# Layer-norm hand-overs in an eight-core encoder step: four held units in passes of 512, 256 and 256 columns, six split slots, fourteen landing slots, and Sqrt in place of pow

## The chip, the cores and the metric

The kernel runs on the 8 cores of one Trainium2 chip. All cores run the same program; five of them hold real data (four with 128 own tokens of the prompt and the 384 before them, one with the 64 sample tokens), the rest hold zeros, and nothing passes between cores. The metric is the device time in microseconds (us) of the slowest core. The program was executed twice for the time before: median 536.53 us (536.45 to 536.61).

## The reference, cut to what matters

```python
def layer_norm(x, g, b):
    mu = mean(x); var = mean(square(x - mu))
    return (x - mu) * rsqrt(var + 1e-5) * g + b

for i in range(2):                       # layer 0: SSD mixer, layer 1: chunked gating MLP
    if i == 0:
        mix = ssd_mixer(x, ...)          # x @ w_in, causal conv, scan, gate, grouped rms, @ w_out (2048 x 1024)
    else:
        h = gelu(x @ w_in + b_in); u, v = split(h)
        mix = (u * spatial(layer_norm(v))) @ w_out          # 2048 x 1024
    x = layer_norm(ALPHA * x + mix, ln1_g[i], ln1_b[i])      # norms 0 and 2
    x = layer_norm(ALPHA * x + square(relu(x @ w1)) @ w2,    # w1 1024 x 4096, w2 4096 x 1024
                   ln2_g[i], ln2_b[i])                       # norms 1 and 3
```

All is float32. The width is 1024, and each core keeps 128 tokens from the first norm on.

## The kernel before, in words

**Units.** All large weights come as one stream of 240 units of 128 x 1024 float32 (512 KB each), in the order of use: 48 for the SSD input (0 to 47), 16 for its output (48 to 63), 64 for the first feed-forward (64 to 127), 16 for v (128 to 143), 16 for u (144 to 159), 16 for the gating output (160 to 175) and 64 for the last feed-forward (176 to 239). Each unit is landed by a DMA of SyncE (SP) in a slot of a ring, rounded by ScalarE to a high part (`weight_hi`, line 884, tile wh), and the rest is formed by VectorE (`weight_lo`, line 1088, wl <- wraw minus wh). TensorE then takes three products in each unit: high x high, low x high, high x low ("hh lh hl", `tokens_unit`, line 551), each over 1024 output columns in two matmuls of 512. A unit of the later stages is thus six matmuls.

**Slots.** Landing slots: RAWS = 16, and EXTRA = 7 more (`wider`), which lie where the SSD inputs lay. They can be filled only when unit 47 is done: SP waits for `unit_done` at 48 before it issues unit WIDER = U_OUT + RAWS + 1 = 65 (the first in a wider slot), with the token copy of x just ahead of it. From there on unit u waits until the rest of unit u - 23 is formed. Split slots: SLOTS = 5 pairs of wh and wl; `weight_hi` of unit u waits until unit u - 5 is done by TensorE. LEAD = 4 tells how many units ahead of TensorE the programs of ScalarE and VectorE write their splits.

**The order of work.** Each engine has one instruction list, written by hand; engines meet by semaphores only. An engine that waits holds all that is behind it in its list.

**The sums before each norm.** `last_units` keeps back the last HELD = 3 units of each of the four sums (output of the SSD, feed-forward, gating output, feed-forward): first the three units' products for columns 0 to 511, then for columns 512 to 1023. So VectorE can take the first half (line 1307, residual; line 1309, `bn_stats`) while TensorE does the second. Then `layer_norm` in VectorE's list: residual and `bn_stats` of the second half, `bn_aggr` (1311), variance plus epsilon (1313), GpSimd's pow (line 445, in `invert_deviation`), the centring (1320), and xn in pieces (1330). TensorE fills its wait with `norm_rows`: four matmuls that spread gain and shift over the partitions and ten that only keep it busy (line 743), and then turns xn by transposes (line 762), which ScalarE rounds (1019) and VectorE finishes (1337, 1344). For norms 0, 1 and 2 VectorE's list has the rests of two units beyond the sum (`weights.upto(last + 2)`) ahead of the norm. Norm 3 writes the output by two DMAs (line 318).

Of the kernel before, what the change touches and what calls it, by code (L numbers as in the profile page):

```python
# [71 lines left out]

def rest_split(S, u):
    return S["w_lo"], u + 1


class Semaphores:
    NAMES = """x_in0 x_in1 x_in2 x_in3 x_in4 x_in5 x_in6 x_in7 x_hi x_lo wdt_in wdt_hi wdt_lo
        params_in heads_in h0_in0 h0_in1 first_hi first_lo w_hi w_lo unit_done half_done consts ws_in ws_masked
# [19 lines left out]
class Memory:  # L99
    def __init__(self, nc, ctx):  # L100
# [40 lines left out]
        self.minus_half = put("minus_half", [P, 1])  # L141
# [133 lines left out]
def sync_program(sp, m, A):  # L275
# [40 lines left out]
    for h in range(2):  # L316
        sp.wait_ge(S["xn_ready"], 3 * len(CHUNKS) + h + 1)
        sp.dma_start(A["y"][:, bank_cols(h)], m.xn[:, bank_cols(h)]).then_inc(S["y_out"], 16)
    sp.wait_ge(S["y_out"], 2 * 16)
# [6 lines left out]
def pool_program(pool, m, A):  # L326
# [5 lines left out]
    pool.memset(m.minus_half[:, :], -0.5).then_inc(S["consts"], 1)  # L332
    pool.memset(m.raw[:, :, 0:HALO], 0.0).then_inc(S["raw_zero"], 1)
    pool.wait_ge(S["consts"], 5)
# [7 lines left out]
    pool.wait_ge(S["consts"], 8)  # L342
# [92 lines left out]
    invert_rms(GROUPS - 2)  # L435
    final_state(GROUPS - 1)
# [5 lines left out]
    def invert_deviation(n):  # L442

        pool.wait_ge(S["ln_shifted"], n + 1)
        pool.tensor_tensor(m.rstd[:, :], m.dev[:, :], m.minus_half[:, :], ALU.pow).then_inc(S["ln_rstd"], 1)  # L445

    invert_deviation(0)

# [4 lines left out]
    invert_deviation(1)  # L453
# [4 lines left out]
    invert_deviation(2)  # L458
    invert_deviation(3)


def tensor_program(pe, m, A):
# [119 lines left out]
    def last_units(u0, kn, tile, bank):  # L582

        for h in range(2):
            for k in range(kn - HELD, kn):
                i = tile(k)
                last = tokens_unit(u0 + k, k, kn, m.kh[:, i], m.kl[:, i], bank, (h,))
                if h == 1:
                    unit_done(last)
                elif k == kn - 1:  # L590
                    last.then_inc(S["half_done"], 1)
# [6 lines left out]
    pe.wait_ge(S["consts"], 8)  # L598
# [47 lines left out]
    def turn_group(g):  # L646

        a = m.act[:, g % 2]
        pe.wait_ge(S["silu_done"], 4 * g + 3)
        wait(pe, S["cbm_ready"], g)  # L650
        wait(pe, S["x_evac"], 2 * g)
        wait(pe, S["yt_lo"], 2 * (g - 1))
        for half in range(2):
            for c in (2 * half, 2 * half + 1):
                for j in range(2):
                    at = (c % 2) * GW + j * P
                    last = pe.transpose(m.ps[:, 2 + half, at:at + P], a[:, 1 + j, c * P:(c + 1) * P], m.ident[:, :])  # L657
            last.then_inc(S["x_turned"], 1)
        wait(pe, S["btok_ready"], g)
        for c in range(NCH):  # L660
            last = pe.transpose(m.ps[:, 4, c * P:(c + 1) * P], a[:, 0, c * P:(c + 1) * P], m.ident[:, :])
        last.then_inc(S["b_turned"], 1)
        pe.wait_ge(S["mv_ready"], g + 1)
        if g == 0:
            pe.wait_ge(S["consts"], 9)
# [71 lines left out]
    out_units(range(7, 16 - HELD))  # L737
    pe.wait_ge(S["yt_lo"], 16)
    last_units(U_OUT, 16, lambda k: k, 0)
# [5 lines left out]
    def norm_rows(n, warm):  # L745

        first = R_NORM + 4 * n
        for h in range(2):
            last = row(2 + h, first + h)
        last.then_inc(S["norm_gain"], 1)  # L750
        for h in range(2):
            last = row((6 if n else 4) + h, first + 2 + h)
        last.then_inc(S["norm_shift"], 1)
        for _ in range(warm):
            row(0 if n else 6, first)
# [20 lines left out]
    def ffn(layer, u0):  # L776
        n = 2 * layer
        norm_rows(n, WARM_NORM)
        for b, (kind, c) in enumerate(FFN_BLOCKS):
# [10 lines left out]
            else:  # L790
                for k in range(KT):
                    t = 8 * layer + 2 * c + k // 4 + 1
                    i = 8 * (c % 2) + k
                    if c < 3 or k < KT - HELD:
                        unit_done(tokens_unit(u0 + 8 * b + k, 8 * c + k, 32, m.kh[:, i], m.kl[:, i], 4,
                                              hi_ready=(S["hid_hi"], t), lo_ready=(S["hid_lo"], t)))
                    if c == 2 and k == MID:
                        turn_hidden(layer, 3)
                if c == 3:
                    last_units(u0 + 8 * b - 8 * c, 32, lambda k: k % 16, 4)  # L800
# [9 lines left out]
    norm_rows(1, WARM_NORM - 2)  # L810
    spread_bias(0, R_BIAS + 4)
# [54 lines left out]
    for k in range(16):  # L866
# [3 lines left out]
        if k < 16 - HELD:  # L870
            unit_done(tokens_unit(U_CMO + k, k, 16, m.kh[:, k], m.kl[:, k], 4, hi_ready=(S["uv_hi"], t), lo_ready=(S["uv_lo"], t)))
    last_units(U_CMO, 16, lambda k: k, 4)
# [4 lines left out]
def scalar_program(act, m, A):  # L877
# [136 lines left out]

    def round_normed(n, last):
        weights.upto(last + LEAD)
# [38 lines left out]

    round_normed(0, U_FFN0 - 1)
# [13 lines left out]
    for h in range(2):  # L1070
# [5 lines left out]
        round_uv(h)  # L1076
    round_normed(2, U_FFN1 - 1)
    ffn(1, U_FFN1)
    weights.upto(UNITS - 1)


def vector_program(dve, m, A):
# [3 lines left out]
    def weight_lo(u):  # L1086
        dve.wait_ge(S["w_hi"], u + 1)
# [157 lines left out]
    dve.wait_ge(S["consts"], 8)  # L1245
# [47 lines left out]
    def layer_norm(n, last, bank):  # L1293
# [7 lines left out]
        for h in range(2):  # L1301
            at = bank_cols(h)
            if h == 0:
                dve.wait_ge(S["half_done"], n + 1)
            else:
                dve.wait_ge(S["unit_done"], last + 1)
            stt(m.r[:, at], x[:, at], ALPHA, m.ps[:, bank + h, :], ALU.mult, ALU.add).then_inc(S["res_ready"], 1)
            dve.wait_ge(S["res_ready"], 2 * n + h + 1)
            dve.bn_stats(m.st[:, h], m.r[:, at]).then_inc(S["stats"], 1)
        dve.wait_ge(S["stats"], 2 * n + 2)  # L1310
        dve.bn_aggr(m.mv2[:, :], m.st[:, 0:2].rearrange("p a b -> p (a b)")).then_inc(S["stats_aggr"], 1)
        dve.wait_ge(S["stats_aggr"], n + 1)
        ts(m.dev[:, :], m.mv2[:, 1:2], EPS, None, ALU.add).then_inc(S["ln_shifted"], 1)  # L1313
# [3 lines left out]
        def centre(h):  # L1317

            at = bank_cols(h)
            stt(m.r[:, at], m.r[:, at], m.mv2[:, 0:1], gain[:, h], ALU.subtract, ALU.mult).then_inc(S["ln_scaled"], 1)  # L1320

        def finish(a, b):

            h = a * P // BANK
            at = slice(a * P, b * P)
            dve.wait_ge(S["ln_scaled"], 2 * n + h + 1)
            if a == 0:
                dve.wait_ge(S["norm_shift"], n + 1)
                dve.wait_ge(S["ln_rstd"], n + 1)
            stt(m.xn[:, at], m.r[:, at], m.rstd[:, :], shift[:, h, a * P - h * BANK:b * P - h * BANK], ALU.mult, ALU.add  # L1330
                ).then_inc(S["xn_ready"], 1)
# [14 lines left out]
        centre(0)  # L1346
        if n == 3:
            finish(0, KT // 2)
            centre(1)
            finish(KT // 2, KT)  # L1350
            return
        finish(*CHUNKS[0])
        finish(*CHUNKS[1])
        finish(*CHUNKS[2])
        centre(1)
        finish(*CHUNKS[3])
        rest_first_two()
        finish(*CHUNKS[4])
# [212 lines left out]
```

## Time and profile before

| what | value |
|---|---|
| median of 2 executions | 536.53 us |
| the profiled execution's own time | 536.41 us |
| its span (core 5, the slowest; the other cores 532.6 to 533.6) | 534.4 us |
| TensorE busy | 518.6 us (97%) |
| VectorE busy | 468.5 us (88%) |
| ScalarE busy | 372.6 us (70%) |
| GpSimd busy | 101.2 us (19%) |
| granted TensorE clock, mean of each core | 0.996 to 0.999 |
| moved by DMA | 133.18 MB |

The span is the time from the first to the last instruction of the slowest core; the execution's time is 2.0 us more. Busy shares are means over stages with different limits, so each stage has to be read by itself: to about 228 us the SSD input, to 254 us its output, to 350 us the first feed-forward, to 431 us the gating layer, to 527 us the last feed-forward, and then the last norm and the output.

### The profile page before, as it was taken

To read this page: it belongs to the slowest core of one execution; us is meant where nothing else is said; L and a number is where in the kernel's file an instruction comes from. 1 tells how busy PE (TensorE), PEld (TensorE's weight loads), DVE (VectorE), ACT (ScalarE), POOL (GpSimd) and SP (SyncE) were. 2 spreads that over 40 slices of the span, in tenths; PEclk is the share of its full clock that TensorE was granted. 3 is DMA by queue.
4 is the path that set the end of the run, shared out by engine and by line. 5 is a ranking of instruction groups with operands and counts; after the bars stand their busy time and mean duration, and the time that the engine had idled before them with its cause. 6 is when DMAs were issued, how large, how long until landed. Compare 5 with 4: busy or idle time off the path is not lost.

```text
span 534.4 us, 7417 instructions; the slowest of 8 cores (532.6 to 534.4 us)
## 1 busy us (share of the span) xinstructions
PE 518.6 (97%) x2576; PEld 433.4 (81%) x2576; DVE 468.5 (88%) x666; ACT 372.6 (70%) x493; POOL 101.2 (19%) x144
## 2 busy tenths in 40 slices
PE   7999999999999999899999999999999999999995
PEld 5778989898989898877788888878778878888884
DVE  4598969797979797999999898989999989989895
ACT  5495656565656565776498889839767739988880
POOL 1074643434343434220010000000100000000000
PEclk9999999999999999999999999999999999999998
DMA  8899844444444444189999999999999999999961
GB/s 244 201 329 332 312 118 121 136 126 131 121 136 121 137 126 131 51 245 326 335 327 322 337 344 312 338 335 319 322 334 315 330 337 343 319 332 337 324 224 39
DMA packets 38468, 133.18 MB, mean 249 GB/s; under 512 B 5232, under 2 KB 5488, under 8 KB 38368
## 3 DMA queue, kind: packets, MB, share of 16 engines
q1 hardware_dynamic: 37552, 130.04, 76.0%
q0 software_dynamic: 880, 2.67, 1.8%
q8 instruction: 21, 0.34, 0.3%
q14 instruction: 15, 0.12, 0.1%
HBM read 130.55 MB, written 2.15 MB: 248 GB/s over the span
## 4 chain that ended last, share of the span: by engine, by line
PE 77%; DVE 15%; DMA 3%; issue 2%; SPq 2%; POOL 1%; ACT 0%; DVEq 0%; ACTq 0%; POOLq 0%
PE ps L551 41%; PE ps L480 19%; DVE wl L1088 8%; PE ps L533 3%; DMA mask<-mask 3%; PE ps L517 2%; PE ps L680 2%; DVE acc L1132 2%; PE ps L773 1%; PE ps L743 1%; PE ps L657 1%; PE ps L693 1%; POOL mv L395 1%; PE ps L831 1%; SPq L290 1%
## 5 line engine op out<-in xcount | busy, mean ns | idle before, releaser
L1088 DVE TENSOR_TENSOR wl<-wraw,wh 128x1024 fp32r<-128x1024 f32 x183 | 218.4, 1231 | 7.7 <-ACT wh L884 4.5
L884 ACT ACTIVATE wh<-wraw 128x1024 fp32r<-128x1024 f32 x183 | 189.2, 1065 | 27.4 <-PE ps L551 25.9
L480 PE MATMUL ps<-xs,wh 128*128 128x512 f32 x384 | 94.0, 393 | 1.3 <-DVE xs L1099 1.3
L480 PEld LDWEIGHTS ps<-xs,wh 128*128 128x128 f32 x384 | 70.9, 188 | 16.7 <-DVE xs L1099 1.8
L1088 DVE TENSOR_TENSOR wl<-wider,wh 128x1024 fp32r<-128x1024 f32 x56 | 66.0, 1220 | 3.9 <-ACT wh L884 2.2
L1132 DVE SCALAR_TENSOR_TENSOR acc<-raw,conv_w,acc 128x512 f32<-128x512 f32 (+1 forms) x96 | 62.9, 655 | 3.0 <-ACT acc L914 0.4
L884 ACT ACTIVATE wh<-wider 128x1024 fp32r<-128x1024 f32 x56 | 57.0, 1064 | 10.4 <-PE ps L551 10.4
L551 PE MATMUL ps<-wl,kh 128*128 128x512 f32 x192 | 61.7, 391 | 1.9 <-DVE wl L1088 1.9
L551 PE MATMUL ps<-wh,kh 128*128 128x512 f32 x192 | 62.0, 393 | 0.0
L551 PE MATMUL ps<-wh,kl 128*128 128x512 f32 x192 | 61.3, 389 | 0.0
L551 PE MATMUL ps<-wh,nh 128*128 128x512 f32 x192 | 60.3, 397 | 0.6 <-ACT nh L1019 0.6
L551 PE MATMUL ps<-wl,nh 128*128 128x512 f32 x192 | 59.7, 392 | 0.0
L551 PE MATMUL ps<-wh,nl 128*128 128x512 f32 x192 | 59.0, 391 | 0.0
L480 PE MATMUL ps<-xs,wl 128*128 128x512 f32 x192 | 48.6, 389 | 0.0
L551 PEld LDWEIGHTS ps<-wl,kh 128*128 128x128 f32 x192 | 35.9, 188 | 10.7 <-DVE wl L1088 3.3
L445 POOL TENSOR_TENSOR rstd<-dev,minus_half 128x1 f32<-128x1 f32 x4 | 2.2, 553 | 222.2 <-DVE dev L1313 222.2
L551 PEld LDWEIGHTS ps<-wl,nh 128*128 128x128 f32 x192 | 35.8, 188 | 8.5 <-DVE wl L1088 1.1
L551 PEld LDWEIGHTS ps<-wh,kl 128*128 128x128 f32 x192 | 36.0, 188 | 7.6
L480 PEld LDWEIGHTS ps<-xs,wl 128*128 128x128 f32 x192 | 36.0, 188 | 7.5
L551 PEld LDWEIGHTS ps<-wh,nl 128*128 128x128 f32 x192 | 35.8, 188 | 7.6
L551 PEld LDWEIGHTS ps<-wh,kh 128*128 128x128 f32 x192 | 35.6, 188 | 7.0
L551 PEld LDWEIGHTS ps<-wh,nh 128*128 128x128 f32 x192 | 34.9, 188 | 7.5 <-issue 1.1
(170 smaller groups left out, 658.8 us busy)
## 6 DMA issues: line engine op xcount, KB each, us to landing
wraw<-wstream SPq DMA_DIRECT2D x184, 512.0 KB, 18.4
wider<-wstream SPq DMA_DIRECT2D x56, 512.0 KB, 19.0
xr<-x SPq DMA_DIRECT2D x8, 256.0 KB, 6.4
h<-ssm_in POOLq DMA_DIRECT2D x8, 128.0 KB, 3.8
out_ssm_out<-hf POOLq DMA_DIRECT2D x8, 128.0 KB, 4.2
xtok<-x_tok SPq DMA_DIRECT2D x1, 512.0 KB, 6.8
wst<-w_spatial SPq DMA_DIRECT2D x1, 512.0 KB, 12.9
out_v_rows<-v POOLq DMA_DIRECT2D x1, 512.0 KB, 8.0
```

The costliest lines, as they stand in the source:

```text
L290: sp.dma_start(m.xr[:, k], A["x"][k]).then_inc(S["x_in%d" % k], 16)
L395: last = pool.tensor_scalar(m.mv[:, part, e], m.upto[:, :], da[:, h:h + 1], None, ALU.mult)
L480: return mm(m.ps[:, b, :], w[:, s, k * P:(k + 1) * P], x[:, k, :], start=first, stop=last)
L517: last = mm(m.ps[:, b, 0:2 * CT].rearrange("p (a t) -> p a t", a=2), w[:, u % SLOTS, at], m.xs[:, :, k, T - CT:T], start=(k, n) == (0, 0), ...
L533: last = mm(m.ps[:, b, 0:GW], own(x, 4 * half + i), w[:, u % SLOTS, i * GW:(i + 1) * GW], start=(half, n, i) == (0, 0, 0), stop=(half, n, ...
L551: last = mm(m.ps[:, bank + h, :], x, w[:, s, bank_cols(h)], start=k == 0 and part == "hh" and not add, stop=k == kn - 1 and part == "hl")
L657: last = pe.transpose(m.ps[:, 2 + half, at:at + P], a[:, 1 + j, c * P:(c + 1) * P], m.ident[:, :])
L680: mm(m.ps[:, 6, 0:GW], m.btok[:, c], m.xw[:, c], start=c == 0, stop=c == NCH - 2)
L693: last = mm(m.ps[:, 7, e * HD:(e + 1) * HD], m.dec[:, e], m.xdt[:, e * HD:(e + 1) * HD], start=True, stop=True)
L884: f(m.wh[:, u % SLOTS], m.wraw[slot_of(u)], ACT.Copy).then_inc(S["w_hi"], 1)
L1088: tt(m.wl[:, u % SLOTS], m.wraw[slot_of(u)], m.wh[:, u % SLOTS], ALU.subtract).then_inc(S["w_lo"], 1)
L1132: stt(a, r[:, t0 + k:T + k], w[:, k:k + 1], a, ALU.mult, ALU.add).then_inc(S["conv_tap"], 1)
```

## The change

- RAWS goes from 16 to 14 and SLOTS from 5 to 6 (the same memory); LEAD stays 4. WIDER becomes 63.
- Four units are held at each sum, not three. They run in three passes: columns 0 to 511, 512 to 767, 768 to 1023. The last pass accumulates in a bank of its own (`apart_bank`), and VectorE adds it to the residual with one `tensor_tensor` of 256 columns.
- `bn_stats` runs on four pieces of 256 columns; the centring is cut in up to three pieces.
- The deviation is ScalarE's Sqrt (with epsilon as its bias) and the inverse VectorE's `reciprocal`; GpSimd's pow goes from the four norms. Two `load_root` calls put the Sqrt table in ahead of norms 0 and 2.
- The rests of units 65, 129 and 177 are formed by GpSimd, with a semaphore of their own.
- Seven matmuls, not ten, keep TensorE busy in a norm. The output leaves by three DMAs.

```diff
-RAWS = 16
+RAWS = 14
-SLOTS = 5
-LEAD = SLOTS - 1
+SLOTS = 6
+LEAD = 4
-WARM_START, WARM_NORM = 14, 10
-HELD = 3
+WARM_START, WARM_NORM = 14, 7
+def held(n):
+    return 4
+POOL_RESTS = (U_FFN0 + 1, U_V + 1, U_FFN1 + 1)
 def rest_split(S, u):
-    return S["w_lo"], u + 1
+    if u in POOL_RESTS:
+        return S["w_lo_pool"], POOL_RESTS.index(u) + 1
+    return S["w_lo"], u + 1 - sum(v < u for v in POOL_RESTS)
...
+LAST_PIECES = ((0, 4), (4, 6), (6, 8))
+def apart_bank(n):
+    return 1 if n else 6
...
+    def weight_lo(u):                                    # GpSimd
+        pool.wait_ge(S["w_hi"], u + 1)
+        pool.tensor_tensor(m.wl[:, u % SLOTS], m.wraw[slot_of(u)], m.wh[:, u % SLOTS], ALU.subtract).then_inc(S["w_lo_pool"], 1)
...
+        held_units = range(kn - held(n), kn)             # TensorE, last_units
+        for k in held_units:
+            last = tokens_unit(u0 + k, k, kn, m.kh[:, i], m.kl[:, i], bank, (0,))
+        last.then_inc(S["half_done"], 1)
+        for k in held_units:
+            for part in "hh lh hl".split():
+                last = columns(k, part, slice(BANK, BANK + GW), m.ps[:, bank + 1, 0:GW], False)
+        last.then_inc(S["half_done"], 1)
+        for k in held_units:
+            for part in "hh lh hl".split():
+                last = columns(k, part, slice(BANK + GW, UNIT), m.ps[:, apart_bank(n), 0:GW], True)
+            unit_done(last)
...
     def round_normed(n, last):                           # ScalarE
+        weights.upto(last + LEAD - 1)
+        deviation(n)
         weights.upto(last + LEAD)
...
+        residual(0)                                      # VectorE, layer_norm
+        statistics(0)
+        statistics(1)
+        residual(1)
+        statistics(2)
+        dve.wait_ge(S["unit_done"], last + 1)
+        tt(m.r[:, at], m.r[:, at], m.ps[:, apart_bank(n), 0:GW], ALU.add).then_inc(S["res_ready"], 1)
+        statistics(3)
...
-        centre(0)
+        centre(0, 4 if n == 3 else 2)
+        invert()
```

SP's list, from the parameter loads to the first wider slots (wraw and wider: landing slots; xtok: the token copy). Before:

```order
L287 DMA wraw<-wstream 128x1024 x2
L309 DMA rows_x<-rows 96x512 [waits x_lo]
L287 DMA wraw<-wstream 128x1024 x8
L287 DMA wraw<-wstream 128x1024 [waits w_lo] x49
L282 DMA xtok<-x_tok 128x1024 [waits unit_done]
L287 DMA wider<-wstream 128x1024 x7
```

And of the change:

```order
L304 DMA wraw<-wstream 128x1024 x2
L326 DMA rows_x<-rows 96x512 [waits x_lo]
L304 DMA wraw<-wstream 128x1024 x6
L304 DMA wraw<-wstream 128x1024 [waits w_lo] x49
L299 DMA xtok<-x_tok 128x1024 [waits unit_done]
L304 DMA wider<-wstream 128x1024 x7
```

Two units fewer stand ahead of the wait for `unit_done`: units 63 and 64 moved behind it.

VectorE's list from the last rests of the first sum to the first pieces of xn. Before:

```order
L1088 TENSOR_TENSOR wl<-wraw,wh 128x1024 x7
L1088 TENSOR_TENSOR wl<-wider,wh 128x1024
L1307 SCALAR_TENSOR_TENSOR r<-xtok,ps 128x512
L1309 BN_STATS st<-r 128x6
L1307 SCALAR_TENSOR_TENSOR r<-xtok,ps 128x512
L1309 BN_STATS st<-r 128x6
L1311 BN_AGGR mv_81<-st 128x2
L1313 TENSOR_SCALAR dev<-mv_81 128x1
L1320 SCALAR_TENSOR_TENSOR r<-r,mv_81,ps 128x512
L1330 SCALAR_TENSOR_TENSOR xn<-r,rstd,ps 128x128 x2
```

And of the change:

```order
L1143 TENSOR_TENSOR wl<-wraw,wh 128x1024 x5
L1143 TENSOR_TENSOR wl<-wider,wh 128x1024 x2
L1360 SCALAR_TENSOR_TENSOR r<-xtok,ps 128x512
L1365 BN_STATS st<-r 128x6 x2
L1360 SCALAR_TENSOR_TENSOR r<-xtok,ps 128x512
L1365 BN_STATS st<-r 128x6
L1374 TENSOR_TENSOR r<-r,ps 128x256
L1365 BN_STATS st<-r 128x6
L1378 BN_AGGR mv_81<-st 128x2
L1391 SCALAR_TENSOR_TENSOR r<-r,mv_81,ps 128x256
L1397 RECIPROCAL rstd<-dev 128x1
L1405 SCALAR_TENSOR_TENSOR xn<-r,rstd,ps 128x128 x2
```

One rest of eight is gone from it, and after the last matmul stand pieces of 256 columns in place of 512.

GpSimd's list from its last state output on, with its waits. Before:

```order
L440 DMA out_conv_tail<-tail 128x96 [waits tail_copied]
L445 TENSOR_TENSOR rstd<-dev,minus_half 128x1 [waits ln_shifted]
L451 AFFINE_SELECT wst<-wst 128x1024 [waits ws_in,unit_done]
L445 TENSOR_TENSOR rstd<-dev,minus_half 128x1 [waits ln_shifted]
L455 TENSOR_TENSOR vrstd<-dev,minus_half 128x1 [waits v_shifted]
L457 DMA out_v_rows<-v 64x2048 [waits v_ready]
L445 TENSOR_TENSOR rstd<-dev,minus_half 128x1 [waits ln_shifted] x2
```

And of the change:

```order
L465 DMA out_conv_tail<-tail 128x96 [waits tail_copied]
L459 TENSOR_TENSOR wl<-wider,wh 128x1024 [waits w_hi]
L470 AFFINE_SELECT wst<-wst 128x1024 [waits ws_in,unit_done]
L459 TENSOR_TENSOR wl<-wider,wh 128x1024 [waits w_hi]
L474 TENSOR_TENSOR vrstd<-dev,singles 128x1 [waits v_shifted]
L476 DMA out_v_rows<-v 64x2048 [waits v_ready]
```

Each rest on GpSimd waits for its own high part and for nothing of the norm.

## Rows read from the trace of the kernel before

**Rows 1.** The chain of waits, longest pieces: start us, us, what.
```profile
61.45 2.87 PE ps L533 x24
335.85 14.97 PE ps L551 x66
350.83 3.24 PE ps L743 x14
512.10 14.99 PE ps L551 x66
```
**Rows 2.** Busy time by stretch: stretch, length, engines, granted clock, DMA share, GB/s.
```profile
260.00:300.00 40.00, 40.00 (x184) 32.89 (x183) 38.31 (x37) 33.52 (x40) 1.65 (x1) 1.00 1.00 331
500.00:519.50 19.50, 19.50 (x93) 16.26 (x92) 17.24 (x18) 18.13 (x24) 0.00 (x0) 1.00 0.85 279
```
**Rows 3.** Timeline of SP: start us, us, engine line op tiles, count.
```profile
227.37 0.43 SPq L282 DMA_DIRECT2D xtok<-x_tok  x1
227.84 5.13 SPq L287 DMA_DIRECT2D wider<-wstream  x7
```
**Rows 4.** The tile wraw, its last two DMA issues (units 238, 239).
```profile
L287 SPq DMA_DIRECT2D wraw<-wstream x2: 782/920/1058, 498.8 to 499.9; - x2
DMA to landing us min/median/max: 19.6/19.7/19.8
```
**Rows 5.** Timeline of ScalarE, high part of unit 239, core 5; in brackets idle before.
```profile
520.37 1.06 ACT L884 ACTIVATE wh<-wraw 128x1024 fp32r<-128x1024 f32 x1 [0.30 <-PE ps L551]
```
**Rows 6.** The same row on core 7.
```profile
519.62 1.06 ACT L884 ACTIVATE wh<-wraw 128x1024 fp32r<-128x1024 f32 x1 [0.19 <-DMA wraw<-wstream]
```
**Rows 7.** Timeline of VectorE around norm 1.
```profile
339.70 9.47 DVE L1088 TENSOR_TENSOR wl<-wraw,wh 128x1024 fp32r<-128x1024 f32 x8
...
350.87 0.69 DVE L1307 SCALAR_TENSOR_TENSOR r<-xn,ps 128x512 f32<-128x512 f32 x1 [0.37 <-PE ps L551]
351.59 0.69 DVE L1309 BATCH_NORM_STATS2 st<-r 128x6 f32<-128x512 f32 x1
...
353.49 1.00 DVE L1330 SCALAR_TENSOR_TENSOR xn<-r,rstd,ps 128x128 f32<-128x128 f32 x3
...
355.57 0.42 DVE L1344 TENSOR_TENSOR nl<-ps,nh 128x256 fp32r<-128x256 f32 x1
```
**Rows 8.** Timeline of ScalarE ahead of norm 1, high part of unit 129.
```profile
346.85 1.06 ACT L884 ACTIVATE wh<-wraw 128x1024 fp32r<-128x1024 f32 x1 [0.30 <-PE ps L551]
```
**Rows 9.** Timeline of VectorE ahead of norm 0 (rests 58 to 64, then 65).
```profile
244.75 8.03 DVE L1088 TENSOR_TENSOR wl<-wraw,wh 128x1024 fp32r<-128x1024 f32 x7
252.70 1.21 DVE L1088 TENSOR_TENSOR wl<-wider,wh 128x1024 fp32r<-128x1024 f32 x1
```
**Rows 10.** Timeline of TensorE at norm 0.
```profile
251.70 0.50 PE L551 MATMUL ps<-wl,kh 128*128 128x512 f32 x1 [0.17 <-DVE wl L1088]
...
258.18 0.59 PE L762 MATMUL ps<-ident,xn 128*128 128x128 f32 x2 [0.69 <-DVE xn L1330]
```
**Rows 11.** Timeline of GpSimd during the SSD input, group 3.
```profile
116.69 1.97 POOL L365 TENSOR_TENSOR rows<-rows_x,rows 32x512 fp32r<-32x512 f32 x1
```
**Rows 12.** Timeline of VectorE, the same place, and line 1120 undisturbed.
```profile
116.30 1.21 DVE L1088 TENSOR_TENSOR wl<-wraw,wh 128x1024 fp32r<-128x1024 f32 x1
117.43 1.25 DVE L1120 TENSOR_TENSOR raw<-raw,halo 128x3 f32<-128x3 f32 x1
...
211.00 0.16 DVE L1120 TENSOR_TENSOR raw<-raw,halo 128x3 f32<-128x3 f32 x1
```
**Rows 13.** Busy time by stretch after the last matmul (granted clock: third from the end).
```profile
529.00:531.00 2.00, 0.00 (x0) 0.00 (x0) 1.88 (x3) 0.00 (x0) 0.55 (x1) 1.00 0.00 0
531.00:533.00 2.00, 0.00 (x0) 0.00 (x0) 0.88 (x2) 0.00 (x0) 0.00 (x0) 0.53 0.45 173
```
**Rows 14.** Timeline of VectorE, last instruction of norm 3.
```profile
531.17 0.75 DVE L1330 SCALAR_TENSOR_TENSOR xn<-r,rstd,ps 128x512 f32<-128x512 f32 x1
```
**Rows 15.** Groups by line: table loads.
```profile
L931 ACT ACT_TABLE_LOAD x8 | 10.3, 1283 | 0.1
```

More of the change, by code:

```diff
@@ L140, in __init__ @@
         self.after_r = put("after_r", [P, P], F32R)
-        self.minus_half = put("minus_half", [P, 1])
+        singles = put("singles", [P, 3])
+        self.minus_half, self.eps, self.spare = (singles[:, i:i + 1] for i in range(3))
         self.conv_w = put("conv_w", [P, TILES, TAPS + 1])
@@ L440, in pool_program @@
     pool.dma_start(A["conv_tail"], m.tail[:, :, :]).then_inc(S["tail_out"], 16)
[L442 to L447, printed above, removed]
+    weight_lo(U_FFN0 + 1)
     pool.wait_ge(S["unit_done"], U_FFN0 + 8)
@@ L580, in normed_units, with last_units, columns @@
             unit_done(part(k, "hh lh hl"))
[L582 to L591, printed above, removed]
+    def last_units(n, u0, kn, tile, bank):
+        def columns(k, part, at, out, first):
+            i, s, u = tile(k), (u0 + k) % SLOTS, u0 + k
+            if part == "hh":
+                pe.wait_ge(S["w_hi"], u + 1)
+            elif part == "hl":
+                pe.wait_ge(*rest_split(S, u))
+            x = m.kl[:, i] if part == "lh" else m.kh[:, i]
+            w = m.wl if part == "hl" else m.wh
+            return mm(out, x, w[:, s, at], start=first and k == kn - held(n) and part == "hh",
+                      stop=k == kn - 1 and part == "hl")
+        held_units = range(kn - held(n), kn)
+        for k in held_units:
+            i = tile(k)
+            last = tokens_unit(u0 + k, k, kn, m.kh[:, i], m.kl[:, i], bank, (0,))
[4 more added lines that the diff above has]
+        last.then_inc(S["half_done"], 1)
+        if n == 0:
+            pe.wait_ge(S["hf_ready"], GROUPS)
+        for k in held_units:
+            for part in "hh lh hl".split():
+                last = columns(k, part, slice(BANK + GW, UNIT), m.ps[:, apart_bank(n), 0:GW], True)
+            unit_done(last)
     def keep_warm(bank, n):
@@ L754, in norm_rows @@
         for _ in range(warm):
-            row(0 if n else 6, first)
+            row(0 if n else 7, first)
     def turn_normed(n, c):
@@ L1300, in layer_norm, with residual @@
             x = m.xn
-        for h in range(2):
+        def residual(h):
             at = bank_cols(h)
[L1303 to L1306, printed above, removed]
+            dve.wait_ge(S["half_done"], 2 * n + h + 1)
             stt(m.r[:, at], x[:, at], ALPHA, m.ps[:, bank + h, :], ALU.mult, ALU.add).then_inc(S["res_ready"], 1)
-            dve.wait_ge(S["res_ready"], 2 * n + h + 1)
-            dve.bn_stats(m.st[:, h], m.r[:, at]).then_inc(S["stats"], 1)
@@ L1331, in finish, with invert @@
+        def invert():
+            dve.wait_ge(S["ln_shifted"], n + 1)
+            dve.reciprocal(m.rstd[:, :], m.dev[:, :]).then_inc(S["ln_rstd"], 1)
+            dve.wait_ge(S["ln_rstd"], n + 1)
+            dve.wait_ge(S["norm_shift"], n + 1)
+        def finish(a, b, centred):
+            at = slice(a * P, b * P)
+            dve.wait_ge(S["ln_scaled"], 3 * n + centred)
+            stt(m.xn[:, at], m.r[:, at], m.rstd[:, :], within(shift, a, b), ALU.mult, ALU.add
                 ).then_inc(S["xn_ready"], 1)
```

95 lines of the change are left out of this document (55 added, 40 removed).

## The prediction, made before the kernel was run

> **What bounds the kernel now.** I read the chain of waits first, then the stretches with their DMA share, then the timelines of each engine at the four sums. The chain [rows 1] is nearly all TensorE: 66 matmuls of 512 columns in 14.97 us are 0.2268 us each, 1.36 us a unit of six. It is broken at each norm by the 14 spreading and filling matmuls, 3.24 us, in which VectorE makes xn. So a shorter norm should be worth its whole length, if nothing else arrives late.
>
> The second reading says that something will. From 228 us to the end of the weights the 16 DMA engines are full: share 1.00 at 331 GB/s [rows 2] (the first of six stretches of 40 us up to 500 us, all at 327 to 335). A unit of 0.524 MB at that rate takes 1.59 us, while TensorE takes 1.36 us, so the stream is slower than its user and lives on what was landed in advance. That advance is used up just at the end: unit 239 is issued at 499.9 us, lands 19.8 us later, at 519.7 [rows 4], and its high part starts at 520.37, because of TensorE [rows 5]: 0.7 us to spare on core 5. On core 7 the same instruction is released by the DMA itself [rows 6]. The reader is to see that the kernel is bound by matmuls for 500 us and is, at its last units, already level with its weight stream.
>
> **The change, part by part.**
>
> *Two landing slots fewer.* While the SSD input runs, the stream is held by full slots, so what is landed at 227 us is what the slots hold. At 227.37 SP passes the wait for unit 47 and issues the token copy and the first wider slots [rows 3], and the stream is full from there. Before, units up to 64 stand ahead of that point, after, up to 62. The wait itself depends on TensorE and does not move. Units 63 and 64 now go through the saturated stream too, so every later unit lands two units later, 2 x 1.59 = 3.2 us. Bounds: the last two landings are 518.4 and 519.7 [rows 4], 1.3 us apart, which gives 2.6; the 279 GB/s of the last stretch [rows 2] gives 3.8. I take 3.2, since the shift is set by the rate of the whole stream. Unit 239 then lands at 522.9.
>
> The row shows 331 GB/s a core with all cores streaming. The Trainium skill, HBM Reference, section Specifications (TRN2), says that the two cores of a pair share a domain and get about 358 GB/s each; by that figure a unit takes 1.46 us, the shift would be 2.9 us, and no tuning of slots would bring the stream back. The trace's rate is lower and decides.
>
> *The end of the last sum.* From the landing: high part 1.06 us [rows 5], rest 1.21 [rows 9], so the rest of unit 239 is there at 522.9 + 0.03 + 1.06 + 1.21 = 525.2. It is needed by the last matmul of the first pass (0.3 with its start); behind that stand the passes of 256 columns, 24 matmuls. Twenty-four of 256 columns took 2.87 us [rows 1], 0.1196 each. The last matmul ends at about 528.4, against 512.10 + 14.99 = 527.1 now [rows 1]: 1.3 us later. More held columns in later passes also mean that the last unit is wanted earlier before the end: 2.9 us, where three units of 512 took 9 x 0.2268 = 2.0.
>
> *The norm without its waits (1 and 2).* Now 3.24 us from the last matmul to the transposes [rows 1]: residual 0.69 and `bn_stats` 0.69 of 512 columns [rows 7], and so on to xn at 353.49. After: the add of 256 columns 0.42 (as the PSUM subtraction of 256, [rows 7]), `bn_stats` of 256 some 0.42, then, in place of the 1.2 us that aggregate, epsilon and pow take now up to xn, the aggregate some 0.25, the centring of 256 columns 0.45, the reciprocal 0.2 (ScalarE's Sqrt runs beside the centring), and the first xn with its way 0.4: 2.3 us with the starts. The 11 matmuls that TensorE has there take 11 x 3.24 / 14 = 2.55 and set it. Gain 0.70, less 24 x (0.1196 - 0.1134) = 0.15 for the passes: 0.55 us for each of norms 1 and 2. Both ends: 0.15 lost if VectorE's chain does not shorten, 0.9 gained if it alone decides.
>
> *The rests on GpSimd.* This is what norm 0 hangs on, for there VectorE is the bound: eight rests back to back to 253.9 [rows 9], TensorE waits for one of them at 251.70 and for xn at 258.18 [rows 10]. One rest less is 8.03 / 7 = 1.15 us less. But look what a GpSimd `tensor_tensor` does to VectorE. It started at 116.69 while VectorE's rest ran to 117.51, and ended at 118.66 [rows 11]. VectorE's next instruction, the three-column add of line 1120, took 1.25 us instead of 0.16 and ended with it [rows 12]. So the two exclude each other: GpSimd waited for the running one, was let in ahead of the next, and held it. Its own work on 512 columns was then 118.66 - 117.51 = 1.15 us. For 1024 columns I take twice that, 2.3 us; bounds are 1.15 (if columns cost nothing) and 3.9 (twice the whole record). The Trainium skill, SBUF — State Buffer, section Who interferes with whom, has this as a rule: a VectorE instruction with two SBUF inputs contends with a GpSimd one that reads SBUF, and the second blocks fully. By that rule, the trace agrees, the rest that is handed over costs VectorE more than it saves.
>
> At norm 0 the high part of unit 65 is there by about 250.2, in the middle of VectorE's rests. VectorE: 1.15 less, 2.3 more, and 0.5 more for the cut residual, statistics and centring (ten instructions to xn where seven stood): xn comes 1.6 us later. At norm 1 the rests of units 122 to 129 run from 339.70 without a gap [rows 7], and unit 129's high part ends at 346.85 + 1.06 = 347.91 [rows 8]. With six slots it waits for unit 123, not 124, so it comes 1.36 us sooner, at 346.6 by the clock of before. The rest of unit 127 is the sixth of the eight, and 339.70 + 6 x 1.15 is 346.6 too. It is a tie of 0.1 us. I take it that VectorE's next rest is in first, since it starts before its forerunner has ended and GpSimd answers later; then GpSimd runs beside instructions that have one SBUF input and a PSUM one, and costs nothing. At norm 2 VectorE is not behind, and nothing collides.
>
> *Sixth split slot, table loads.* ScalarE may copy one unit sooner; TensorE waits for no high part of the later stages, so nothing is gained but the tie above. The two Sqrt tables are some 1.28 us each [rows 15], hidden by its waits of 0.3 us before each unit [rows 5]; if that cover is gone, 1.3 us each, at norms 0 and 2.
>
> *The last norm.* From the last matmul to the last xn, 531.17 + 0.75 = 531.92, are 4.8 us now [rows 14]. After: 0.5 add, 0.45 statistics, 0.25 aggregate, 0.75 centring, 0.2 reciprocal, 0.75 xn, 0.67 centring, 0.5 and 0.4 the two short xn: 4.45. The output's 2.5 us behind it stay. Gain 0.4.
>
> **The sum.** TensorE's own path: +1.6 (norm 0) - 0.55 - 0.55 + 0.15 (last passes) - 0.4 = +0.25 us, 534.65. The stream's path: +1.3 - 0.4 = +0.9 us, 535.3. The later one sets the end: span 535.3, which is 537.3 us beside the profiled execution's 536.41, and 537.4 beside the median of 536.53.
>
> **The rivals.**
>
> *The stream does not bind and GpSimd does not block* (0.2). Each norm gives 0.55 and the last norm 0.4: 534.4 - 1.65 + 0.15 - 0.4 = 532.5, time 534.5. For it: core 5 still has 0.7 us to spare, and the stream could speed up where TensorE waits. Against: the full DMA share, and core 7, where nothing is to spare [rows 6].
>
> *GpSimd wins the tie at norm 1* (0.2), the case on the slower side. The rest of unit 128 waits 2.3 us, the residual starts some 2 us late, and the transposes stand 4.2 us behind the last matmul instead of 3.24: TensorE's path +1.6 + 1.1 - 0.55 + 0.15 - 0.4 = +1.9, span 536.3, time 538.3. It decides once unit 129's high part is ready before the rest of unit 127 ends; from there this path is longer than the stream's.
>
> *The clock falls in the last sum* (0.05). If TensorE waited enough for its last units to be granted 1.2 GHz for the held passes, 12 x 0.227 + 24 x 0.12 = 5.6 us would double, time about 543. Against: after the last matmul the granted clock is still 1.00 at 529 to 531 with no matmul at all, and 0.53 only in the next stretch [rows 13], while the waits expected are under 1 us each.
>
> *The rest* (0.1): the stream's late units hold ScalarE's list as well (its roundings of the hidden part stand behind unit 232's), up to 1.5 us more, time up to 539.
>
> My forecast, stream-bound with the tie won by VectorE, has 0.45; its own range is 536.7 to 537.9 by the bounds of the shift. The range for 8 in 10 takes in the other two: 534.5 to 539.0. About 2% is what a measurement of this kernel can tell from no change, 10.7 us. No case but the clock comes near it: faster 0.01, within 0.97, slower 0.02.
>
> **What would show it.** In the changed kernel's profile: unit 239 landing near 522.9 and its high part released by the DMA; ScalarE waiting for the stream at each of the last units; GpSimd's rest of unit 65 some 2.3 us after its lock, with a VectorE rest beside it of 3 us and not 1.2; TensorE's transposes 2.6 us behind the last matmul at norms 1 and 2; a last matmul near 528.4. It is wrong if unit 239 still lands before 520.5, or if the three rests of VectorE beside GpSimd stay at 1.22 us.

## The result, and the profile after

The changed kernel takes **537.39 us** (median of 37 executions), the kernel before 536.51 (36): ratio 1.0022, 95% interval 1.0015 to 1.0029. It is 0.9 us slower, clear of noise but within 2%. The profiled execution took 537.65 us, its span 535.9 (core 5, as before). Here and in the tables below a median is over all executions and a ratio over those in which no die ran at a lower clock, which a few executions of any kernel show.

Spans and mean granted clocks of the slowest and the quickest core:

```profile
core 2: 530.7 us, clock 0.998
core 5: 535.9 us, clock 0.999
```

Before, all cores lay between 532.6 and 533.6 us but for core 5 (534.4). Now cores 0 and 5 are longer than they were, and core 2 is 2.7 us shorter: the cores have moved apart. This is one execution, and another core is the slowest in the next. Over the executions at the full clock the median span of each core is 533.1 to 534.5 us, and that of the slowest one 535.6. For the kernel before, on the chip of the second comparison below, they are 533.1 to 533.4 and 534.2. So, as far as two chips can be compared, a typical core gained nothing, and the slowest of eight lost.

The end of the chain of waits (start us, us, what), against [rows 1]:

```profile
349.86 2.56 PE ps L780 x11
...
429.74 2.56 PE ps L780 x11
437.44 14.32 PE ps L569 x62
452.83 21.93 DMA wraw<-wstream
479.82 19.91 DMA wraw<-wstream
503.29 18.88 DMA wraw<-wstream
526.31 2.89 PE ps L611 x24
```

Two things are to be seen. The pieces behind the sums of norms 1 and 2 are 2.56 us long (11 matmuls), where they were 3.24 (14). And from 452 us the chain runs through landings of weights, where before it was one string of matmuls. The last matmul ends at 526.31 + 2.89 = 529.20 us, 2.1 later than before.

The last two issues of the tile wraw (units 238 and 239), against [rows 4], and the high parts of these units in ScalarE's timeline, against [rows 5]:

```profile
L304 SPq DMA_DIRECT2D wraw<-wstream x2: 672/934/1197, 503.3 to 504.5; - x2
DMA to landing us min/median/max: 18.9/18.9/18.9
```
```profile
522.19 1.06 ACT L922 ACTIVATE wh<-wraw 128x1024 fp32r<-128x1024 f32 x1 [0.20 <-DMA wraw<-wstream]
523.44 1.06 ACT L922 ACTIVATE wh<-wraw 128x1024 fp32r<-128x1024 f32 x1 [0.19 <-DMA wraw<-wstream]
```

Unit 239 lands at 504.5 + 18.9 = 523.4 us, 3.7 later than before, and its high part starts 0.04 us behind that: the 0.7 us to spare are gone. It is no matter of the last units alone. ScalarE's waits, by line and releaser (us in total, times, longest), in the kernel before and then in the changed one:

```profile
ACT wh L884 <- DMA wraw<-wstream: 1.4, 1, 1.4
```
```profile
ACT wh L922 <- DMA wraw<-wstream: 12.4, 23, 1.9
...
ACT wh L922 <- DMA wider<-wstream: 7.2, 14, 1.2
```

The stretch in which the stream had time to spare is now full as well: share 1.00 and 331 GB/s, where [rows 2] had 0.85 and 279. Behind it the granted clock stays 1.00 in the stretch in which [rows 13] had 0.53; the last matmul is now 2.1 us nearer to that stretch:

```profile
500.00:519.50 19.50, 18.55 (x79) 13.37 (x79) 16.25 (x16) 16.78 (x22) 0.00 (x0) 1.00 1.00 331
...
531.00:533.00 2.00, 0.00 (x0) 0.00 (x0) 1.90 (x5) 0.00 (x0) 0.00 (x0) 1.00 0.03 11
```

Norm 1 in VectorE's timeline, against [rows 7]: the last rests, the first residual, the add of 256 columns, the first xn.

```profile
343.12 3.49 DVE L1143 TENSOR_TENSOR wl<-wider,wh 128x1024 fp32r<-128x1024 f32 x3
347.03 0.69 DVE L1360 SCALAR_TENSOR_TENSOR r<-xn,ps 128x512 f32<-128x512 f32 x1 [0.42 <-PE ps L569]
...
349.90 0.42 DVE L1374 TENSOR_TENSOR r<-r,ps 128x256 f32<-128x256 f32 x1 [0.28 <-PE ps L611]
...
351.74 0.61 DVE L1405 SCALAR_TENSOR_TENSOR xn<-r,rstd,ps 128x128 f32<-128x128 f32 x2
```

From the add to the first xn are 1.84 us; VectorE has 0.42 us of idle time ahead of the residual, so it is not behind.

Norm 0, against [rows 9, 10]: VectorE's rests of units 58 to 62 and then 63 and 64, the first residual; TensorE's last matmul of the first pass (it waits for a rest), the spreading and filling matmuls, and the transposes; and GpSimd's rests (units 65, 129 and 177) from three stretches of its timeline.

```profile
244.42 5.76 DVE L1143 TENSOR_TENSOR wl<-wraw,wh 128x1024 fp32r<-128x1024 f32 x5
250.09 2.35 DVE L1143 TENSOR_TENSOR wl<-wider,wh 128x1024 fp32r<-128x1024 f32 x2
252.36 0.68 DVE L1360 SCALAR_TENSOR_TENSOR r<-xtok,ps 128x512 f32<-128x512 f32 x1
```
```profile
251.36 0.50 PE L569 MATMUL ps<-wl,kh 128*128 128x512 f32 x1 [0.17 <-DVE wl L1143]
...
254.57 2.72 PE L780 MATMUL ps<-rows,sel 96*128 96x512 f32 x11
257.13 0.48 PE L799 MATMUL ps<-ident,xn 128*128 128x128 f32 x2
```
```profile
249.50 5.21 POOL L459 TENSOR_TENSOR wl<-wider,wh 128x1024 fp32r<-128x1024 f32 x1 [3.55 <-ACT wh L922]
...
346.99 2.41 POOL L459 TENSOR_TENSOR wl<-wider,wh 128x1024 fp32r<-128x1024 f32 x1 [75.25 <-ACT wh L922]
...
425.68 3.56 POOL L459 TENSOR_TENSOR wl<-wraw,wh 128x1024 fp32r<-128x1024 f32 x1 [30.32 <-ACT wh L922]
```

GpSimd's record at 249.50 is 5.21 us long, and no rest of VectorE beside it is longer than usual: 2.35 us for two. As I read it, GpSimd was not let in until the rests ended at 252.44, and then took 254.71 - 252.44 = 2.27 us, beside residual and statistics. At 346.99, where it finds no rest to wait for, the record is 2.41 us. On all eight cores of this run the first record is 5.21 to 5.23 us.

### The profile page after: what moved, and what is told of

It is laid out like the page before. It is cut to its first block, busy times and chain, and to the rows that moved or that the text cites. A ratio compares the mean times of both kernels' runs of the same rounds, so it can differ in the third digit from the quotient of the medians.

```text
span 535.9 us, 7517 instructions; the slowest of 8 cores (530.7 to 535.9 us)
## 1 busy us (share of the span) xinstructions
PE 520.0 (97%) x2615; PEld 433.3 (81%) x2615; DVE 467.5 (87%) x679; ACT 373.5 (70%) x501; POOL 110.9 (21%) x144
## 4 chain that ended last, share of the span: by engine, by line
PE 65%; DVE 14%; DMA 14%; SPq 2%; issue 2%; ACT 2%; POOL 1%; DVEq 0%; ACTq 0%; POOLq 0%
PE ps L569 27%; PE ps L498 19%; DMA wraw<-wstream 11%; DVE wl L1143 8%; PE ps L551 3%; DMA mask<-mask 2%; PE ps L535 2%; PE ps L611 2%; PE ps L717 2%; PE ps L780 2%; DVE acc L1187 2%; PE ps L694 1%; PE ps L730 1%; POOL mv L414 1%; ACT wh L922 1%
## 5 line engine op out<-in xcount | busy, mean ns | idle before, releaser
L1143 DVE TENSOR_TENSOR wl<-wraw,wh 128x1024 fp32r<-128x1024 f32 x175 | 208.3, 1231 | 11.5 <-ACT wh L922 11.1
L922 ACT ACTIVATE wh<-wraw 128x1024 fp32r<-128x1024 f32 x176 | 179.2, 1061 | 20.2 <-DMA wraw<-wstream 12.4
L1143 DVE TENSOR_TENSOR wl<-wider,wh 128x1024 fp32r<-128x1024 f32 x61 | 71.8, 1219 | 5.7 <-ACT wh L922 5.6
L922 ACT ACTIVATE wh<-wider 128x1024 fp32r<-128x1024 f32 x63 | 64.2, 1065 | 15.3 <-DMA wider<-wstream 7.2
L569 PE MATMUL ps<-wl,kh 128*128 128x512 f32 x176 | 57.0, 396 | 2.9 <-DVE wl L1143 2.8
L569 PE MATMUL ps<-wh,kl 128*128 128x512 f32 x176 | 56.0, 391 | 0.8 <-DVE kl L1450 0.8
L569 PE MATMUL ps<-wh,kh 128*128 128x512 f32 x176 | 56.8, 396 | 0.0
L569 PEld LDWEIGHTS ps<-wl,kh 128*128 128x128 f32 x176 | 32.7, 188 | 13.9 <-DVE wl L1143 7.5
L414 POOL TENSOR_SCALAR mv<-upto,da_h 128x128 fp32r<-128x128 f32 x32 | 27.5, 873 | 50.7 <-PE ps L705 36.6
L569 PEld LDWEIGHTS ps<-wh,kh 128*128 128x128 f32 x176 | 32.4, 188 | 6.9 <-ACT wh L922 0.5
```

The costliest lines, as they stand in the source:

```text
L414: last = pool.tensor_scalar(m.mv[:, part, e], m.upto[:, :], da[:, h:h + 1], None, ALU.mult)
L569: last = mm(m.ps[:, bank + h, :], x, w[:, s, bank_cols(h)], start=k == 0 and part == "hh" and not add, stop=k == kn - 1 and part == "hl")
L922: f(m.wh[:, u % SLOTS], m.wraw[slot_of(u)], ACT.Copy).then_inc(S["w_hi"], 1)
L1143: tt(m.wl[:, u % SLOTS], m.wraw[slot_of(u)], m.wh[:, u % SLOTS], ALU.subtract).then_inc(S["w_lo"], 1)
```

## The experiments

The theory after the result: with its slots as they were, the change would be some 2 to 3 us faster; the two landing slots taken from the stream make it stream-bound, and the slowest core pays it all back. The rivals: the slots are innocent and the norms brought nothing; the sixth split slot or GpSimd's rests cost something; the end of the sum is slow for a reason of its own. Each comparison has its own chip and its own time of the kernel before; the changed kernel as it stands was run again only in the third.

**First comparison: the slots undone, the slots alone, and an earlier start.** WIDER is the first unit in a slot that lies where the SSD inputs lay. SP stands at its last unit ahead of WIDER until a plain slot is free, and only then sees that unit 47 is done.

```diff
e1_slots_back, against the changed kernel
-RAWS = 14
+RAWS = 16
-SLOTS = 6
+SLOTS = 5
e2_slots_only, against the kernel before
-RAWS = 16
+RAWS = 14
-SLOTS = 5
-LEAD = SLOTS - 1
+SLOTS = 6
+LEAD = 4
e5_wider_sooner against the changed kernel, e6_before_wider_sooner against the kernel before
-WIDER = U_OUT + RAWS + 1
+WIDER = U_OUT + RAWS
```

> The changed kernel with the slots of before (16 landing, 5 split), all else of the change kept. Stream theory (two landing slots fewer make every late unit land two units, some 3.4 us, later, and that eats what the norms gain): unit 239 lands again near 519.7 us, the last matmul ends near 525.3 us, time 534.0 us (533.4 to 534.6), 2.5 us under before. Rival, the shorter norms gain nothing and the slots are free: 537.4 us as the change. Rival, the sixth split slot is what the four held units need: slower than the change, 538 us or more.

> The kernel before with only the slots of the change (14 landing, 6 split, LEAD 4). Stream theory: unit 239 lands near 523 us, its rest is there at 525.4, the last matmul ends near 527.8 instead of 527.1, time 537.1 us (536.8 to 537.6). Rival, the loss lies in the norms' part (held units, GpSimd rests, Sqrt): 536.5 us, no change.

> The changed kernel with WIDER one unit sooner, so that SP does not stand behind the rest of unit 48 when unit 47 is done: the saturated stream begins near 223.3 us instead of 226.6. Stream theory: every late unit lands 3.3 us sooner, time 534.1 us (533.5 to 534.8). Rival, the end is set by ScalarE, VectorE or GpSimd and not by landings: 537.4 us.

> The kernel before with WIDER one unit sooner, the same edit as in the run above. Stream theory: the stream comes some 3.5 us sooner but TensorE set the end already, so 536.4 us (536.1 to 536.6), at most the waits of core 7 gained. Rival, the kernel before was itself bound by its stream: 533.5 us.

On this chip cores 4 and 5 were granted a clock of 0.96 to 0.97 in the kernel before as well (its median 548.27 us), so only the other six are compared, over the executions in which all six had at least 0.99. The longest span of the six, median: before 534.0 us (12 executions, 533.5 to 536.0), slots back 532.6, slots alone 535.2, wider sooner in the changed kernel 532.5, in the kernel before 534.3. So the signs came as expected: the slots alone cost 1.2 us here, and either way of helping the stream makes the changed kernel shorter than before. The times that were expected can't be compared with this chip's. The last of the four tells the most. In the kernel before, the last high part of the slowest of its six cores, core 2, is still released by TensorE, and its chain is matmuls (ScalarE's timeline, then the chain of waits):

```profile
521.33 1.06 ACT L884 ACTIVATE wh<-wraw 128x1024 fp32r<-128x1024 f32 x1 [0.29 <-PE ps L551]
```
```profile
513.06 14.99 PE ps L551 x66
```

On that core unit 239 has landed by 515.7 us, 5.6 ahead of this high part, and the kernel gained nothing by the earlier stream (534.0 to 534.3 us for the six cores; ratio of the whole times 0.9961, 0.9893 to 1.003, which shows no change). So the kernel before was bound by TensorE, if by little; the changed one gains by the same edit, and is bound by its stream.

**Second comparison, on another chip, where all cores were granted the same clock as in the first result.** The same two remedies again, both together, and only the sixth split slot undone:

```diff
e10_split_slots_5, against the changed kernel
-SLOTS = 6
+SLOTS = 5
e7_both, against the changed kernel
-RAWS = 14
-WIDER = U_OUT + RAWS + 1
-SLOTS = 6
+RAWS = 16
+WIDER = U_OUT + RAWS
+SLOTS = 5
```

> The changed kernel with the slots of before (16 landing, 5 split) and WIDER one unit sooner. Stream theory: the stream is then late nowhere and TensorE's own path sets the end: last matmul near 524.9 us on an undisturbed core, time 533.5 us (533.0 to 534.2), faster than either edit alone by 0.5 us at most. Rival, ScalarE, VectorE or GpSimd hold the last units: 535 us or more.

> The changed kernel with 16 landing and 5 split slots, as in e1_slots_back, whose cores 4 and 5 ran at a lower clock: its six other cores had spans of 530.1 to 533.3 us. Stream theory: 534.0 us (533.4 to 535.2). Rival, the slots are free: 537.4 us.

> The changed kernel with WIDER one unit sooner, as in e5_wider_sooner, whose cores 4 and 5 ran at a lower clock: its six other cores had spans of 529.9 to 532.5 us. Stream theory: 534.1 us (533.4 to 535.0). Rival, the end is not set by landings: 537.4 us.

> The changed kernel with 14 landing slots but 5 split slots: the sixth pair alone undone. Stream theory: the sixth pair only moves ScalarE's wait from TensorE to the DMA, 537.4 us (537.0 to 537.9) as the change. Rival, the sixth pair carries the gain of the held units: slower than the change by over 1 us.

| kernel | us | against before (536.36), 95% interval |
|---|---|---|
| slots back | 533.35 | 0.9941 (0.9923 to 0.9959) |
| wider sooner | 533.45 | 0.9949 (0.9933 to 0.9965) |
| both | 533.72 | 0.9948 (0.9932 to 0.9964) |
| five split slots, fourteen landing | 534.70 | 0.9975 (0.9965 to 0.9985) |

The chain of waits of slots back, and the last high part in its ScalarE timeline:

```profile
498.20 10.90 PE ps L569 x48
509.97 12.26 PE ps L569 x54
522.23 2.88 PE ps L611 x24
```
```profile
518.24 1.06 ACT L922 ACTIVATE wh<-wraw 128x1024 fp32r<-128x1024 f32 x1 [0.30 <-PE ps L569]
```

The landings are out of the chain, TensorE releases the last high part again, and the last matmul ends at 525.11 us, 2.0 ahead of the 527.1 of [rows 1]. Both remedies together give no more than either, which agrees with TensorE's path setting the end then. What the earlier start does shows in SP's timeline of wider sooner (core 6), against [rows 3]: the token copy and the first wider slots are issued some 4 us sooner, and no slot was added.

```profile
223.10 0.33 SPq L299 DMA_DIRECT2D xtok<-x_tok  x1
223.47 5.04 SPq L304 DMA_DIRECT2D wider<-wstream  x7
```

The fourth kernel missed its forecast of 537.4 us. It has the changed kernel's fourteen landing slots, should have been as slow, and was 1.7 us faster than the kernel before. Beside the first row of the table it differs in the landing slots alone, so two of these cost 1.35 us on this chip, and not all of what the norms gave. Its landings were not as late as in the first result (chain of waits, and the last high part, core 6):

```profile
499.92 19.22 DMA wraw<-wstream
523.27 2.89 PE ps L611 x24
```
```profile
520.40 1.06 ACT L922 ACTIVATE wh<-wraw 128x1024 fp32r<-128x1024 f32 x1 [0.17 <-DMA wraw<-wstream]
```

It is stream-bound too, but its last matmul ends at 526.16 us. Either the sixth split slot costs nearly 3 us, or the stream is faster on this chip than it was in the first result.

**Third comparison, to tell these two apart.** The changed kernel itself, the one with five split slots, and the slots alone in the kernel before, side by side on another chip; and a probe of GpSimd, which follows below.

> The changed kernel itself, beside the run below on the same chip. If the sixth split slot costs nothing, it must here be as fast as with five, 534.7 us or so, and the 537.4 us of before was another chip's stream. If the sixth slot costs, 537.4 us (536.9 to 537.9) here too.

> The changed kernel with five split slots and still 14 landing slots, again. It took 534.7 us where I had expected 537.4, so the stream theory as I held it, landing slots alone, missed. Chip theory: the same time as the changed kernel beside it (within 0.4 us). Split-slot theory: 534.7 us (534.2 to 535.3), some 2.5 us under the changed kernel, with unit 239 landing 2 to 3 us sooner.

> The kernel before with only the slots of the change (14 landing, 6 split), again, since two cores ran at a lower clock in e2_slots_only and the other six had spans of 532.2 to 534.9 us. Stream theory: 537.1 us (536.7 to 537.8) against 536.4 before, with ScalarE waiting for landings. Rival, the loss lies in the norms' part: 536.4 us.

| kernel | us | against before (537.91), 95% interval |
|---|---|---|
| the change | 541.02 | 1.0051 (1.0030 to 1.0072) |
| the change with five split slots | 541.08 | 1.0065 (1.0046 to 1.0085) |
| the slots alone | 540.84 | 1.0061 (1.0044 to 1.0078) |

With five split slots or six the time is the same within what these runs can tell: it was the chip. The one kernel with five took 534.70 us there and takes 541.08 here. The change costs 3.1 us here, where it had cost 0.9, and the slots alone cost 2.9, as much within the intervals. That the change and its form with five split slots agree within 0.4 us was expected; the times that were expected, 534.7 to 537.4 us, were those of other chips, and all three kernels are slower. ScalarE's waits in the changed kernel, and its last high part, on this chip (core 5):

```profile
ACT wh L922 <- DMA wraw<-wstream: 17.9, 34, 1.2
...
ACT wh L922 <- DMA wider<-wstream: 9.8, 17, 1.2
```
```profile
525.67 1.06 ACT L922 ACTIVATE wh<-wraw 128x1024 fp32r<-128x1024 f32 x1 [0.18 <-DMA wraw<-wstream]
```

And in the kernel before with fourteen and six slots (core 0):

```profile
ACT wh L884 <- DMA wraw<-wstream: 15.5, 25, 2.1
```
```profile
525.68 1.06 ACT L884 ACTIVATE wh<-wraw 128x1024 fp32r<-128x1024 f32 x1 [0.18 <-DMA wraw<-wstream]
```

The last high part starts at the same moment in both, with the norms of the change and without them. Those are the slowest cores; counted from each core's first wider issue, the median over the eight is 296.9 us in either kernel. Once the stream sets the end, the norms ahead of it no longer count. The same count for the kernels with fourteen landing slots: 294.1 us in the first result (292.6 to 295.95 over its cores), 292.2 in the second comparison (five split slots), and in the third 296.9 with six split slots and 297.7 with five (293.2 to 299.3). So there are some 5 us between the last two chips, over 177 units, and among the cores of one execution it is up to 6 us as well.

**The probe: who is let in.** The kernel before, with eight GpSimd subtractions of 1024 columns (both operands the same tile) put in at fixed units of the first feed-forward, each in the middle of VectorE's rests; from unit 98 to 121 a three-column add stands behind each rest of VectorE. ScalarE waits for all eight ahead of u. They compute nothing that is used.

```diff
+    for n in range(8):                                   # GpSimd
+        pool.wait_ge(S["unit_done"], U_FFN0 + 12 + 6 * n)
...
+        pool.tensor_tensor(m.u[:, 0:UNIT], half, half, ALU.subtract).then_inc(S["probe"], 1)
...
+        if U_FFN0 + 34 <= u < U_FFN0 + 58:               # VectorE, behind the rest of unit u
+            tt(m.halo[:, u - U_FFN0 - 34], m.rms[:, 0:HALO], m.inv_rms[:, 0:HALO], ALU.add)
```

> The kernel before with eight more GpSimd subtractions of 128x1024 from SBUF in the first feed-forward, six units apart (their result goes into the u tile and is overwritten), and, beside units 34 to 57 of that stage, a three-column VectorE add with two SBUF inputs behind each rest. Small-instruction theory: a VectorE rest behind a rest is let in ahead of a waiting GpSimd, so beside plain rests GpSimd's record grows by the time it waits and VectorE's stays 1.22 us when its list is full; where VectorE has an idle stretch GpSimd enters and the next rest takes up to 3.4 us. Behind a small add GpSimd gets in, and the add takes up to 2.3 us. Rival, my first reading: GpSimd enters after whichever instruction is running, and every probe stretches one VectorE instruction by up to 2.3 us.

From here on the rows are core 3's. GpSimd's timeline, three places, and VectorE's at the same places (the first as a row by line, of two rests: shortest, median and longest in ns, then first and last start):

```profile
276.13 2.36 POOL L459 TENSOR_TENSOR u<-wst 128x1024 f32<-128x1024 f32 x1 [3.88 <-PE ps L558]
...
294.51 10.15 POOL L459 TENSOR_TENSOR u<-wst 128x1024 f32<-128x1024 f32 x1 [7.45 <-PE ps L558]
...
312.26 2.92 POOL L459 TENSOR_TENSOR u<-wst 128x1024 f32<-128x1024 f32 x1 [5.29 <-PE ps L558]
```
```profile
L1096 DVE TENSOR_TENSOR wl<-wraw,wh x2: 1212/2060/2909, 275.5 to 276.7; 128x1024 fp32r<-128x1024 f32 x2
```
```profile
293.75 6.89 DVE L1096 TENSOR_TENSOR wl<-wider,wh 128x1024 fp32r<-128x1024 f32 x6
...
312.20 1.21 DVE L1096 TENSOR_TENSOR wl<-wraw,wh 128x1024 fp32r<-128x1024 f32 x1
313.33 1.86 DVE L1098 TENSOR_TENSOR halo<-rms,inv_rms 128x3 f32<-128x3 f32 x1
```

At 276.13 GpSimd is let in ahead of the next rest, which takes 2.91 us, as the prediction had it. At 294.51 the same instruction waits 8 us while VectorE's rests run past it at 1.15 us each, as at norm 0 of the changed kernel. So neither theory of the expectation holds: VectorE had no idle time at either place. With small adds between the rests it is let in at the first add each time, and the add takes 1.86 us where one with nothing beside it takes 0.15; all 32 cases of the eight cores are such, four on each. The longest wait is on core 0 (tile u):

```profile
L459 POOL TENSOR_TENSOR u<-wst x1: 17804/17804/17804, 284.8 to 284.8; 128x1024 f32<-128x1024 f32 x1
```

What decides between the first and the second case is **not settled**: instruction and neighbours are alike. What does differ is how long the running rest has been under way when GpSimd's record starts. At the place of this longest wait the four cores with 1.04 to 1.06 us were let in at once, and the four with 1.06 to 1.08 were passed by 14 rests; at 294.51 and its like on three other cores, 0.72 to 0.75 were let in and 0.77 was passed. It is no single threshold: 0.54 was passed on all eight cores at norm 0 of the changed kernel, and 0.56 to 0.61 let in at 276.13 and its like. Only these moments came up, and none was set on purpose. The Trainium skill, SBUF — State Buffer, section Who interferes with whom, has it that a VectorE instruction with two SBUF inputs contends with a GpSimd one that reads SBUF, and that the order of issue decides who blocks. That they exclude each other, the runs agree with (2.91 us, not 1.21, for the rest that is held). By order of issue GpSimd would have run ahead of the rest that VectorE began next; at 294.51 and at 249.50 in the changed kernel it did not, so the measurement decides, and a sum can't be built on that order.

## Why the prediction was right, and which step was not

The time came out as forecast (537.39 us against 537.4), by the path that was forecast, with one step wrong and some terms off. That it agrees to 0.01 us is chance: the span is 0.6 over its forecast, and the profiled execution (537.65 against 537.3) 0.35 over.

- **Two units later in the stream**: right. On the slowest core unit 239 lands at 523.4 us, forecast 522.9. Counted from each core's own first wider issue, the shift is 1.2 to 4.8 us with a median of 3.15 over the eight cores, against 3.2; the slowest core has 4.1. What a shift of this size costs depends on the chip: 1.35 us in the second comparison and 2.9 in the third.
- **The end of the last sum**: the last matmul ends 5.8 us behind the landing, forecast 5.5, so the last matmul came 2.1 us later than before and not 1.3 (0.5 of that from the landing, 0.3 from here). The last norm gave 0.6 and not 0.4: its part behind the last matmul is 6.7 us, where it was 7.3. Together the span is 535.9 us, forecast 535.3; the time of the profiled execution lies 1.75 us above it, where it was 2.0.
- **Norms 1 and 2**: right. From the last matmul to the transposes 3.24 became 2.56, set by TensorE's eleven matmuls. The transposes, compared on core 5, gained some 0.6 us at each, forecast 0.55.
- **Norm 0**: this step failed. The prediction took it that GpSimd's rest is let in ahead of VectorE's next one and puts xn 1.6 us later. It was passed by the remaining rests on every core and then ran beside residual and statistics, which took no longer than at norm 1 (0.68 and 0.43 us), as forecast for that norm. From SP's first wider issue to the transposes are 257.13 - 227.49 = 29.64 us, before 258.18 - 227.84 = 30.34 [rows 3, 10]: 0.7 us gained. GpSimd's own 2.3 us were right (2.27); [rows 11, 12] were the case with a small add behind the rest, where the probe finds the add blocked each time. So norm 0 gained as much as the other norms, and not the loss of 1.6 us that was forecast; TensorE still waits 0.17 us for a rest, twice. Being passed cost nothing either. With five split slots GpSimd comes only after the rests (its row below, third comparison, core 5), and the transposes stand 29.6 us behind the first wider issue there too.

```profile
254.86 2.41 POOL L459 TENSOR_TENSOR wl<-wider,wh 128x1024 fp32r<-128x1024 f32 x1 [8.95 <-ACT wh L922]
```

- **The tie at norm 1** did not arise on the slowest core: the stream had made unit 129 late, and GpSimd starts at 346.99, when the rests are over. On cores 1 and 2, where TensorE still released unit 129's high part, it came as close as forecast: GpSimd starts 0.12 us after VectorE has begun its last rest, waits for that one, and holds nothing.
- **TensorE's own path** was therefore mis-sized, 534.65 forecast. With the slots back, where it alone sets the end, the slowest core's span is 531.9: 2.3 us of the difference are norm 0. This hid in the prediction, since the stream's path was the later one in either case. Where the stream does not bind, it shows: with the slots back the norms are worth 3.0 us (0.9941), and not the loss of 0.25 that the path was forecast to have.
- **The rivals.** "The stream does not bind and GpSimd does not block" was right in its second half; its price, 534.5, is near what the kernel with five split slots took on the faster chip (534.7), but by chance, since that kernel is bound by its stream too. "GpSimd wins the tie" was seen on no core. The clock did not fall. The range was right for the first result, but the third comparison (541.02) lies above it, on a chip whose kernel before is 1.4 us slower.

**The better version** is the changed kernel with one constant put back by one, WIDER = U_OUT + RAWS, or with the old slots: 533.4 us beside 536.36, 0.5 to 0.6% faster than before. Neither was run on the chip of the third comparison, where the stream is slower, so what they give there is open.

## What to carry to other kernels

When a kernel's stream is slower than its user, landing slots and the moment from which the stream is saturated are part of the critical path: two slots of 1.6 us took back from 1.35 us to all of what four shorter norms gave, by the chip, and an issue that does not stand behind an unneeded wait gave it back at no memory. Ask of every shorter wait what arrives last once it is shorter, and on which core. A kernel with two bounds 1 us apart should be timed on more than one chip, since they move apart by several us.

## What the runs showed of the hardware

- The rate of the weight stream differs from chip to chip, and from core to core in one execution: 292.2, 294.1 and 296.9 to 297.7 us, medians of eight cores, from the first wider issue to the last high part, with 293.2 to 299.3 on the cores of one chip. The kernel before moved little by this (536.36 to 537.91 us), the stream-bound one with five split slots from 534.7 to 541.1.
- A waiting GpSimd `tensor_tensor` can be passed by many back-to-back VectorE instructions with two SBUF inputs (records of 5.21, 10.15 and 17.80 us), so the length of its record is no measure of its work. Whether it is passed goes with the moment at which it comes within a running rest, to some 0.02 us, by no rule that these runs show. A three-column VectorE add between them let it in each of 32 times, and took 1.86 us instead of 0.15.
- GpSimd's subtraction of 1024 columns takes 2.27 us counted from the end of the rest that it waited for, twice that of 512 columns counted so (1.15, on 32 partitions); its record where it waits for nothing is 2.41.
